# State-space scan: the direct term D x by tokens on VectorE and GpSimd instead of diagonal products on TensorE

### What does this kernel compute?

```python
xdt = xs * dt[..., None]
a_cs = jnp.cumsum(a_dt, axis=-1)
l_mat = jnp.exp(_segsum(a_dt))
cb = jnp.einsum('bclgn,bcsgn->bcgls', c_in, b_in)
y_diag = jnp.einsum('bcgls,bgrcls,bcsgrp->bclgrp', cb, l_mat, xdt)
decay_states = jnp.exp(a_cs[..., -1:] - a_cs)
states = jnp.einsum('bclgn,bgrcl,bclgrp->bcgrpn', b_in, decay_states, xdt)
# prev: the states carried from chunk to chunk
y_off = jnp.einsum('bclgn,bcgrpn,bgrcl->bclgrp', c_in, prev, jnp.exp(a_cs))
y = y_diag + y_off + xs * d.astype(f32).reshape(G, R, 1)      # the direct term is the last one
y = y.reshape(bsz, L, M2_D_INNER) * jax.nn.silu(z.astype(f32))
yg = y.reshape(bsz, L, G, M2_D_INNER // G)
yg = yg * lax.rsqrt(jnp.mean(yg * yg, axis=-1, keepdims=True) + NORM_EPS)
y = yg.reshape(bsz, L, M2_D_INNER) * norm_g.astype(f32)
return y.astype(h.dtype) @ w_out
```

### What was edited?

The diagonal products with `skip_diag` leave TensorE. VectorE forms `x_skip = D x` by tokens from the turned x; for the first chunk of a group it adds it to the output itself, for the others GpSimd adds it to the scaled carried output (`carry`) ahead of VectorE's sum. GpSimd also takes over the decayed x (`state_weights`) and the low part (`y_low`). On ScalarE the first exponential of the next unit moves ahead of the square sum. D is packed by heads instead of channels. `off_scaled` holds the step count of VectorE's scaling, and `carried` the count of GpSimd's adds.

```diff
--- before.py
+++ after.py
@@ -70,7 +70,7 @@
     ("ffn_post", 16), ("conv_w", 2 * 3 * 2 * FC), ("conv_b", 2 * 2 * FC),
     ("ada_b", 2 * ADA), ("norm_mix", 16), ("norm_mlp", 16), ("final", 8), ("lam_re", 32),
     ("lam_im", 32), ("log_dt", 32), ("s5_d", 8), ("b_glu", 16), ("m2_conv_w", 4 * XC),
-    ("m2_conv_b", XC), ("m2_d", ZC), ("m2_norm", ZC), ("dt_bias", 1), ("a_log", 1), ("sinks", 16),
+    ("m2_conv_b", XC), ("m2_d", NH2), ("m2_norm", ZC), ("dt_bias", 1), ("a_log", 1), ("sinks", 16),
     ("inv_freq", 1), ("rope_sign", 1), ("tok", P),
 ]:
     VECS[_name] = (_at, _cols)
@@ -253,7 +253,7 @@
     acs_part = [place(f"acs_part{k}", T, f32r, offset=A0 + (14 + 2 * k) * KB)[0:32, :] for k in range(2)]
     y_tok, y_scaled = place("y_tok", T, offset=S0), place("y_scaled", T, offset=S0 + 2 * KB)
     y_off, z_gate = place("y_off", T, offset=S0 + 4 * KB), place("z_gate", T, offset=S0 + 6 * KB)
-    xdt, skip_diag = place("xdt", T, offset=S0 + 8 * KB), place("skip_diag", T, offset=S0 + 10 * KB)
+    xdt, x_skip = place("xdt", T, offset=S0 + 8 * KB), place("x_skip", T, offset=S0 + 10 * KB)
     acs_t, dt_t, decay, ea_t = (place(f"tok{k}", P, offset=S0 + 12 * KB + 512 * k) for k in range(4))
     prev, xdtd = place("prev", T, offset=S0 + 14 * KB), place("xdtd", T, offset=S0 + 16 * KB)
     bc_tok = place("bc_tok", 2 * P, offset=S0 + 18 * KB)
@@ -277,6 +277,11 @@
 
     def offs_before(i):
         return i - (i + 3) // 4
+
+    def carried(i):
+        return offs_before(i) + 1
+
+    off_scaled = {}
 
     def y_block(t, i):
         grp, c = divmod(i, NB)
@@ -1039,17 +1044,14 @@
             if c:
                 pe.wait_ge(sem("prev_done"), 3 * grp + c)
                 nc.tensor.matmul(bank(1), xblk(20 + grp, c), prev[:, :], start=True, stop=True).then_inc(sem("off_psum"), 1)
-            pe.wait_ge(sem("skip_set"), grp + 1)
             pe.wait_ge(sem("xdt_done"), i + 1)
             pe.wait_ge(sem("m_a"), i + 1)
             for q_ in range(4):
                 if q_ == 2:
                     pe.wait_ge(sem("m_b"), i + 1)
-                nc.tensor.matmul(bank(0, P, off=q_ * P), xblk(4 * grp + q_, c), skip_diag[:, q_ * P:(q_ + 1) * P], start=True, stop=False)
-                for s in range(2):
-                    hh = 2 * q_ + s
+                for hh in (2 * q_, 2 * q_ + 1):
                     last = nc.tensor.matmul(bank(0, 64, off=hh * 64), lmat[near(i)][:, hh * P:(hh + 1) * P], xdt[:, hh * 64:(hh + 1) * 64],
-                                            start=False, stop=(s == 1))
+                                            start=True, stop=True)
             last.then_inc(sem("y_psum"), 1)
             if c < NB - 1:
                 pe.wait_ge(sem("xdtd_done"), 3 * grp + c + 1)
@@ -1797,10 +1799,11 @@
         gate_tanh(0)
         for i in range(UNITS2):
             more, c = i + 1 < UNITS2, i % NB
+            if more:
+                decays(i + 1, 0)
             y_norm(i)
             if more:
                 bc_copy(i + 1)
-                decays(i + 1, 0)
             y_deviation(i)
             if more:
                 decays(i + 1, 1)
@@ -2659,18 +2662,17 @@
         tiles("m2_x", conv4, (xc, 2), (C["conv"], 2), (C["step"], 4), splits="inside", then=decay_parts)
         dve.wait_ge(sem("m2_act"), M2_STEP["cdec_done"])
 
+        def head_skip(i):
+            o = 8 * (i // NB)
+            return vs("m2_d", o, o + 8).rearrange("p (a o) -> p a o", o=1).broadcast_to([P, 8, 64])
+
         def token_x(i):
 
-            c = i % NB
             dve.wait_ge(sem("xt_psum"), i + 1)
             if i:
                 dve.wait_ge(sem("y_psum"), i)
+            nc.vector.tensor_tensor(as3(x_skip[:, :], 8), as3(bank(5), 8), head_skip(i), MUL)
             nc.vector.tensor_tensor(as3(xdt[:, :], 8), as3(bank(5), 8), per_head(dt_t, i), MUL).then_inc(sem("xdt_done"), 1)
-            if c < NB - 1:
-                dve.wait_ge(sem("xdt_done"), i + 1)
-                if states_before(i):
-                    dve.wait_ge(sem("st_psum"), states_before(i))
-                nc.vector.tensor_tensor(as3(xdtd[:, :], 8), as3(xdt[:, :], 8), per_head(decay, i), MUL).then_inc(sem("xdtd_done"), 1)
 
         def weights(i, a):
 
@@ -2687,7 +2689,7 @@
         def y_carried(i):
 
             dve.wait_ge(sem("off_psum"), offs_before(i) + 1)
-            chain(nc.vector.tensor_tensor(as3(y_off[:, :], 8), as3(bank(1), 8), per_head(ea_t, i), MUL))
+            off_scaled[i] = mark(nc.vector.tensor_tensor(as3(y_off[:, :], 8), as3(bank(1), 8), per_head(ea_t, i), MUL))
 
         def y_gated(i):
 
@@ -2696,11 +2698,9 @@
             if i:
                 dve.wait_ge(sem("back_psum"), i)
             if i % NB:
-                chain(nc.vector.tensor_tensor(y_tok[:, :], bank(0), y_off[:, :], ADD))
-                src = y_tok[:, :]
-            else:
-                src = bank(0)
-            nc.vector.scalar_tensor_tensor(y_tok[:, :], src, 0.5, z_gate[:, :], MUL, MUL).then_inc(sem("gated"), 1)
+                dve.wait_ge(sem("m2_pool"), carried(i))
+            chain(nc.vector.tensor_tensor(y_tok[:, :], bank(0), (y_off if i % NB else x_skip)[:, :], ADD))
+            nc.vector.scalar_tensor_tensor(y_tok[:, :], y_tok[:, :], 0.5, z_gate[:, :], MUL, MUL).then_inc(sem("gated"), 1)
 
         def state(i):
 
@@ -2716,11 +2716,6 @@
             dve.wait_ge(sem("y_std"), i + 1)
             chain(nc.vector.reciprocal(y_std[:, :], y_std[:, :]))
             nc.vector.tensor_scalar(std_diag[:, :], ident[:, :], y_std[:, 0:1], None, MUL).then_inc(sem("ydiag_done"), 1)
-
-        def y_low(i):
-
-            dve.wait_ge(sem("y_hi"), i + 1)
-            nc.vector.tensor_tensor(y_block(a_lo, i), as3(y_scaled[:, :], 4), y_block(a_hi, i).bitcast(f32), SUB).then_inc(sem("y_lo"), 1)
 
         token_x(0)
         weights(0, 0)
@@ -2730,8 +2725,6 @@
             more, c = i + 1 < UNITS2, i % NB
             if c:
                 y_carried(i)
-            if i:
-                y_low(i - 1)
             y_gated(i)
             if c < NB - 1:
                 state(i)
@@ -2747,7 +2740,6 @@
                 split_lo()
             if more:
                 gate_z(i + 1)
-        y_low(UNITS2 - 1)
         g.after(8)
         oc = Count()
 
@@ -2998,13 +2990,25 @@
             grp, c = divmod(i, NB)
             gp.dma_start(cols18[i % 2][2:18, :], acs_dram[16 * grp:16 * grp + 16, c * P:(c + 1) * P]).then_inc(sem(f"acs_col{i % 2}"), 16)
 
-        def skips(grp):
-            for q_ in range(4):
-                ins = gp.tensor_scalar(skip_diag[:, q_ * P:(q_ + 1) * P], ident[:, :], v("m2_d", 4 * grp + q_), None, MUL)
-            ins.then_inc(sem("skip_set"), 1)
+        def state_weights(i):
+
+            gp.wait_ge(sem("xdt_done"), i + 1)
+            if states_before(i):
+                gp.wait_ge(sem("st_psum"), states_before(i))
+            gp.tensor_tensor(as3(xdtd[:, :], 8), as3(xdt[:, :], 8), per_head(decay, i), MUL).then_inc(sem("xdtd_done"), 1)
+
+        def carry(i):
+
+            gp.wait_ge(dve_step, off_scaled[i])
+            gp.wait_ge(sem("xdt_done"), i + 1)
+            gp.tensor_tensor(y_off[:, :], y_off[:, :], x_skip[:, :], ADD).then_inc(sem("m2_pool"), 1)
+
+        def y_low(i):
+
+            gp.wait_ge(sem("y_hi"), i + 1)
+            gp.tensor_tensor(y_block(a_lo, i), as3(y_scaled[:, :], 4), y_block(a_hi, i).bitcast(f32), SUB).then_inc(sem("y_lo"), 1)
 
         head_rows(0)
-        skips(0)
         gp.wait_ge(sem("m2_dve"), M2_STEP["acs_split"])
         for grp in range(4):
             for k in range(2):
@@ -3015,19 +3019,26 @@
         load_rows(0, 0)
         load_rows(0, 1)
         load_cols(1)
-        for i in range(UNITS2 - 1):
+        for i in range(UNITS2):
+            more, c = i + 1 < UNITS2, i % NB
             if i == 2 * NB:
                 gp.wait_ge(sem("y_psum"), 2 * NB)
                 head_rows(1)
-            gp.wait_ge(sem("diff0"), i + 1)
-            load_rows(i + 1, 0)
-            gp.wait_ge(sem("diff1"), i + 1)
-            load_rows(i + 1, 1)
+            if more:
+                gp.wait_ge(sem("diff0"), i + 1)
+                load_rows(i + 1, 0)
+            if c < NB - 1:
+                state_weights(i)
+            if more:
+                gp.wait_ge(sem("diff1"), i + 1)
+                load_rows(i + 1, 1)
             if i + 2 < UNITS2:
                 load_cols(i + 2)
-            if i % NB == NB - 1:
-                gp.wait_ge(sem("y_psum"), i + 1)
-                skips(i // NB + 1)
+            if c:
+                carry(i)
+            if i:
+                y_low(i - 1)
+        y_low(UNITS2 - 1)
         gp.wait_ge(sem("y_lo"), UNITS2)
         single_adds()
         single_adds()
@@ -3115,7 +3126,7 @@
                       ("lam_re", "s5_lambda_re_2"), ("lam_im", "s5_lambda_im_2")]:
         put(name, feat(i[key]))
     put("log_dt", feat(np.repeat(i["s5_log_dt_2"][0], 64)))
-    put("m2_d", feat(np.repeat(i["m2_d_2"][0], 64)))
```

(1 more changed line is left out.)

### What does the profiler show before the change?

The page is one execution under the profiler, slowest core; times in us unless marked ns, Lnnn a source line. Parts: engine busy times, 40 slices in busy tenths (PEclk is TensorE's granted clock), DMA queues, the critical chain, the costliest instruction groups (busy, mean ns, idle before and its releaser), DMA issues.

```text
span 2523.3 us, 34462 instructions
## 1 busy us (share of the span) xinstructions
PE 2368.9 (94%) x12994; PEld 1990.8 (79%) x12994; DVE 1429.5 (57%) x1988; ACT 1064.6 (42%) x1545; POOL 455.3 (18%) x408
## 2 busy tenths in 40 slices
PE   9999998888899999879798999999999999999998
PEld 8788877767788788667588888888877778988887
DVE  5675677857477757668735423336656642542433
ACT  5553543435545334543344313325446652431331
POOL 0230232322333223135410000011002201000001
PEclk9999999899899999979899999999999999999999
DMA  5345552212235455343121222222211202222221
GB/s 199 136 181 178 182 178 95 94 61 88 89 122 189 160 176 188 136 161 139 70 100 68 100 100 97 87 79 99 103 52 36 70 34 101 84 100 99 86 98 67
DMA packets 56346, 282.49 MB, mean 112 GB/s; under 512 B 7996, under 2 KB 19008, under 8 KB 28336
## 3 DMA queue, kind: packets, MB, share of 16 engines
q1 hardware_dynamic: 34144, 213.84, 23.6%
q0 software_dynamic: 12560, 58.80, 6.7%
q10 hardware_dynamic: 9536, 8.39, 1.0%
HBM read 265.14 MB, written 15.86 MB: 111 GB/s over the span
## 4 chain that ended last, share of the span: by engine, by line
PE 76%; DVE 13%; ACT 5%; issue 3%; POOL 2%; DMA 0%; ACTq 0%; DVEq 0%; SPq 0%; POOLq 0%
PE ps L470 22%; PE ps L471 21%; PE ps L472 21%; DVE w_lo L1843 3%; ACT w_hi L1114 2%; PE ps L1017 1%; PE ps L1018 1%; PE ps L1019 1%; POOL gl L2863 1%; DVE tg L1908 1%; DVE v L2484 1%; PE ps L1051 1%; POOL sqsum L2791 1%; DVE ada_w L1851 1%; PE ps L790 1%
## 5 line engine op out<-in xcount | busy, mean ns | idle before, releaser
L470 PE MATMUL ps<-h_hi,w_hi 128*128 128x512 f32 (+1 forms) x2016 | 743.3, 369 | 35.0 <-DVE w_lo L1843 21.1
L471 PE MATMUL ps<-h_lo,w_hi 128*128 128x512 f32 (+1 forms) x2016 | 732.6, 363 | 0.0
L472 PE MATMUL ps<-h_hi,w_lo 128*128 128x512 f32 (+1 forms) x2016 | 732.0, 363 | 0.0
L1843 DVE TENSOR_TENSOR w_lo<-raw,w_hi 128x2048 fp32r<-128x2048 f32 x193 | 442.1, 2291 | 463.1 <-ACT w_hi L1114 462.9
L1114 ACT ACTIVATE w_hi<-raw 128x2048 fp32r<-128x2048 f32 x193 | 369.0, 1912 | 391.5 <-PE ps L472 389.2
L470 PEld LDWEIGHTS ps<-h_hi,w_hi 128*128 128x128 f32 x2016 | 387.7, 192 | 102.0 <-issue 19.7
L470 PE MATMUL ps<-a_hi,w_hi 128*128 128x512 f32 (+1 forms) x1164 | 428.6, 368 | 30.4 <-DVE f L2300 13.7
L471 PEld LDWEIGHTS ps<-h_lo,w_hi 128*128 128x128 f32 x2016 | 388.2, 193 | 57.7 <-issue 1.0
L472 PEld LDWEIGHTS ps<-h_hi,w_lo 128*128 128x128 f32 x2016 | 388.1, 192 | 57.5
L471 PE MATMUL ps<-a_lo,w_hi 128*128 128x512 f32 (+1 forms) x1164 | 424.9, 365 | 0.0
L472 PE MATMUL ps<-a_hi,w_lo 128*128 128x512 f32 (+1 forms) x1164 | 424.8, 365 | 0.0
(11 more groups left out here) (397 smaller groups left out, 2716.3 us busy)
## 6 DMA issues: line engine op xcount, KB each, us to landing
raw<-weights_dram SPq DMA_DIRECT2D x161, 1024.0 KB, 4.8
ada_w<-ada_dram POOLq DMA_DIRECT2D x48, 1024.0 KB, 5.1
raw<-weights_dram SPq DMA_DIRECT2D x32, 704.0 KB, 4.0
par<-par_dram SPq DMA_DIRECT2D x8, 1152.0 KB, 7.9
par_dram<-plane POOLq DMA_DIRECT2D x10, 512.0 KB, 3.9
tab<-tab_dram SPq DMA_DIRECT2D x8, 512.0 KB, 5.7
x_tok<-x_rows_dram SPq DMA_DIRECT2D x4, 512.0 KB, 5.8
x<-x_in_dram SPq DMA_DIRECT2D x1, 2048.0 KB, 14.2
```

What stands on the lines that cost most here:

```text
L470: nc.tensor.matmul(dst, w_hi[:, o:o + P], rhs_hi, start=start, stop=False)
L471: nc.tensor.matmul(dst, w_hi[:, o:o + P], rhs_lo, start=False, stop=False)
L472: return nc.tensor.matmul(dst, w_lo[:, o:o + P], rhs_hi, start=False, stop=last)
L1843: nc.vector.tensor_tensor(w_lo[:, o], raw[:, o], w_hi[:, o].bitcast(f32), SUB).then_inc(w_split, 1)
```

### How fast was the old version?

| | us |
|---|---|
| median of 3 runs | 2524.06 (2520.86 to 2525.45) |
| the profiled execution | 2525.14, span of its trace 2523.3 |
| TensorE busy | 2368.9 (94% of the span) |
| VectorE busy | 1429.5 (57%) |
| ScalarE busy | 1064.6 (42%) |
| GpSimd busy | 455.3 (18%) |

### What was expected?

The prediction took TensorE to bound the scan, busy for all of a 52 us stretch. It summed 2524 - 16 (products) + 1.5 (group changes) + 2.5 (end waits) = 2512 us, in 2505 to 2521.

### Did it help?

New time over old: 0.9968, so close to no change.

The changed kernel takes 2516.68 us (median of 7 runs, 2513.1 to 2517.83) against 2524.06 us before; the ratio is 0.9968, with a 95% interval of 0.9959 to 0.9977. It is faster by 7.4 us, where 12 us were forecast.

What follows compares the result with a forecast made beforehand.

Steps and rivals of the forecast that it cites:

- The size of the products: Scan on TensorE: two diagonal passes per feature block hold 0.28 us, 17.9 us over 16 units; 16 us counted as gain.
- weight loads that would lose cover: TensorE in the scan: part of the 17.9 us may come back at the remaining products, leaving 16 us.
- The stall at the group changes: Three group changes in the scan: 0 to 1 us of stall on each, 1.5 us together.
- the margin of the normalisation diagonal: Unit with weight splits: diagonal ready 1.7 us before TensorE's use; shorter unit takes 1 us, GpSimd's add most of the rest.
- The waits behind the last unit: End of scan: TensorE's waits for last gated block and low part grow by about 1.4 and 0.9 us, near 2.5 us.
- The other side: Most scan units: GpSimd operations at 2.7 us or more delay the gate, about 1.2 us each, some 2530 us; slower: 0.09.
- The 2.72 us that the forecast called an add: GpSimd adds of 128x512: 1.57 us where little competed, 2.72 us in the feed-forward part.
- a lighter VectorE: Scan: VectorE sheds decayed x and the low part, takes the direct term, so has time for it; no size given.

### Why the prediction had the direction right and the gain too large

**The cause of the gain.** TensorE sets the time of the scan, and the change takes the diagonal products of D off it. With these products left out of the kernel before and nothing else changed (its output then lacks D x), the time fell by 13.4 us (2511.54 against 2524.93 us, ratio 0.9946, 0.9928 to 0.9965). With all moves made but equal products kept on TensorE, the kernel was slower than before (2528.24 against 2523.79 us, ratio 1.0018, 1.0008 to 1.0027). So the whole gain comes from the products, and the moves cost: of some 13.4 us, 7.4 us were left.

**The size of the products was read too high.** Each of these float32 products stands in the trace as two passes, a weight load and a product each. A block of 128 channels had six passes before the change, two of 128 moving columns for the diagonal product and four of 64 for the chunk products; four are left. The forecast took 0.28 us for the two from the chain of waits, 17.9 us over 64 blocks, and counted 16 us. The chain cuts the row where a line's first product starts, and these starts are not evenly spaced at a change of width: the two wide passes get 0.28 us and the four narrow ones 0.39 us. The weight loads of the same stretch in the kernel before are evenly spaced (start, duration):

```profile
1878.31 0.30 PEld L1048 LDWEIGHTS ps<-skip_diag,xbc 128*128 128x128 f32 x2
1878.53 0.53 PEld L1051 LDWEIGHTS ps<-xdt,lmat 128*128 128x128 f32 x4
1878.98 0.30 PEld L1048 LDWEIGHTS ps<-skip_diag,xbc 128*128 128x128 f32 x2
```

Here the two take 0.22 us and the four 0.45 us, together the same 0.67 us. A block of four passes takes 0.43 us after the change: every pass costs about 0.11 us, with 128 moving columns or with 64. Two passes are then 0.22 us, a unit saves 0.88 us, 16 units 14.1 us, 1.9 us less than counted. The forecast had held back 1.9 us of its 17.9 us for weight loads that would lose cover; the loads follow each other every 0.11 us before and after, so it is the 0.28 us that was read too high. The unit length shows it: 13.26 us before, 12.38 us after. The Trainium skill, "TensorE: Matmul & The Clock Gate", section "LDWEIGHTS (loading the stationary operand)", gives the nanoseconds of a weight load as the number of its columns divided by 1.2, by estimate 107 ns for 128 columns. The trace agrees with it: 16 passes in a row, with only 64 columns moving in each, took 1.73 us, 108 ns each.

**The stall at the group changes was sized 1.5 us and took 2.2 us, and TensorE waited for something else.** The forecast looked at the margin of the normalisation diagonal. What came late was the second low half of the weight split, which VectorE makes behind the gate: TensorE waited 0.6 us for it at each of three changes, and the turn back starts 8.67 us after the first turn in place of 7.99 us. The diagonal cost only another 0.05 us. Neither cause is enough alone. With the products left out and no way over GpSimd there is no wait; with that way and the products kept, there is none either; with the shorter unit and the add of each group's last chunk put back on VectorE, the wait is gone and the unit is 11.53 us in place of 12.24 us.

**The waits behind the last unit were right in their sum.** TensorE's waits for the last gated block and for its low part were forecast to grow by 1.4 and 0.9 us, near 2.5 us in all. They grew from 1.71 to 3.59 us and from 2.62 to 3.23 us, by 1.9 and 0.6 us. The two misses cancel, so the agreement of the sum is in part luck. Without the products, but with no move, the first wait is 1.84 us; with the whole change but the add of each group's last chunk back on VectorE it is 2.85 us. So 0.74 us of its growth belong to the way over GpSimd.

**What the sum did not have: the clock behind the first of these waits.** In the changed kernel the granted clock is 0.50, the lower of its two levels (1.2 GHz), for 5.6 us behind the 3.59 us wait, and the 36 products that follow take 11.1 us where the kernel before took 8.3 us at 1.00. With three spare products put into the wait the clock stayed at 1.00 and they took 8.3 us. That is 2.8 us, a little more than the two waits together grew.

The account, by the traces: 14.1 us from the products, less 2.2 us at the group changes, 2.5 us of waits and 2.8 us of slow clock, is 6.6 us. The medians differ by 7.4 us, with an interval of 5.8 to 10.3 us by the ratio's bounds, which holds it. Over the scan the two traces differ by 7.5 us: 0.9 us of that is a slow first unit in one trace of the kernel before (17.76 us, 16.83 us in a second trace). Against the 12 us forecast, 1.9 us are missing in the products, 0.7 us at the group changes and 2.8 us through the clock.

**The other side did not come.** This was the strongest rival: the gate comes too late in most units, which would have made it some 2530 us. It needed GpSimd at 2.7 us an operation; GpSimd took 1.27 us, and VectorE's wait of 1.5 us for the add stayed hidden under TensorE's work in all units but the last of each group. The 2.72 us that the forecast called an add is the mean of a product in the feed-forward part, and its 1.57 us is the mean of eight subtractions with a median of 1.33 us and one of 3.32 us. The forecast also counted on a lighter VectorE; it was busy for 1432.5 us of the trace after and 1429.5 us before.

**What stays open** is what makes the clock fall at that place. In four traces it fell, after waits of 1.84, 2.85, 3.59 and 3.75 us; in these no diagonal-sized (128x128) products stood among the last unit's chunk products, and none were put into the wait. In the three traces with such products ahead of the wait it held, after 1.71 us (two traces) and 2.70 us; it held too with spare products in the wait, 1.00 us of which was left. So the length of the wait alone does not decide it; the work ahead of the wait may, but there is one trace for most kernels, not all of them from the same chip, so chance is not excluded. At the first unit, where TensorE waits 3.5 us in all eight traces, the clock falls in every one, the kernel before included; its two traces differ there by 0.9 us, as the products run slowly from the end of the wait in one and only from over 1 us later in the other.

### What carries over to other kernels?

Price a pass on TensorE over a whole repeating block of passes, not by the piece that a chain of waits hands to one line; here a pass of 64 columns cost as much as one of 128. Work moved to an idle engine was free here only where the next unit covered the round trip: look for the places without cover, here the change of group and the end of the loop, and for everything that stands behind the lengthened step in its engine's order, here a weight split. Where TensorE is left waiting at such a place, look at the granted clock behind the wait as well as at the wait.

### What did the runs show of the hardware?

In the changed kernel some VectorE instructions with all operands in SBUF took longer when they began while an element-wise operation of GpSimd ran. The gate multiplication (128x512) took 0.69 us in 13 of 16 units before, and 0.83 us in the three in which GpSimd was making diagonals of D; after, its median was 0.92 us and its longest 1.25 us. The diagonal (128x128) took 0.29 us in every unit before, and 0.88 us at the group changes after, while GpSimd's decayed x ran from 1906.60 to 1908.02. VectorE's sum with an operand in PSUM, which ran beside GpSimd's low part, kept its 0.69 us in all 12 units. The Trainium skill, "SBUF — State Buffer", section "Who interferes with whom", says that a VectorE instruction with two SBUF inputs contends with a GpSimd instruction that reads SBUF, that VectorE in a mode with two ports contends with GpSimd too, and that there the one that issues later waits for the whole of the other. The trace agrees: the diagonal that began at 1907.22, behind the decayed x, ended at 1908.10, 0.08 us after it, and a multiplication of 128x512 that began at 1906.44, ahead of it, kept its 0.68 us.

GpSimd's operations of 128x512 took 1.27 to 1.29 us on average in the scan. Its product of the same size in the feed-forward part of the kernel before took 2.72 us on average, between 1.53 and 3.17 us, so the mean of one stage is not the price in another. What lengthens it there was not tested.
